# One core, two encoder layers: three norms made by token, and the entry of gated linear attention in another order

## The chip, the cores and the metric

The kernel runs on one core of one Trainium2 chip. The metric is the device time of one execution in microseconds (us): the median of a few runs. PE is the engine that multiplies matrices (TensorE), with PEld its weight loads; DVE is VectorE, ACT is ScalarE, POOL is GpSimd, and SP issues most of the DMAs.

## The reference, cut to what matters

Two layers run on 512 prompt tokens and 32 sample tokens, D = 1024, all fp32. Layer 1, and the two places that matter here:

```python
def _rms_norm(x, g):
    return x * rsqrt(mean(x * x, axis=-1) + 1e-6) * g

# each layer
hn = _rms_norm(x, norm_mix_g) * (1.0 + sc1) + sh1      # sc, sh, g from c @ w_mod
x  = x + g1 * mixer(hn)
hn = _rms_norm(x, norm_ffn_g) * (1.0 + sc2) + sh2
x  = x + g2 * swiglu(hn)

# mixer of layer 1
gq, gk, gv, glr, gr, u, o_pre, i_pre, f_pre = split(hn @ c_w_in)
log_alpha = log_sigmoid(glr @ gla_w_gate + gla_b_gate) / 16     # glr has 16 columns
# GLA, 4 heads, in chunks of 64 tokens, cum = cumsum(log_alpha) in a chunk:
att = (q * exp(cum - ref)) @ (k * exp(ref - cum)).T             # causal
o   = att @ v + (q * exp(cum)) @ S
S   = exp(last) * S + (k * exp(last - cum)).T @ v
# mLSTM, 4 heads: gates i_pre + b, log_sigmoid(f_pre + b), one row of tokens a head
```

There are four such norms and a final one: q = 0 ahead of layer 0's mixer, 1 ahead of its feed-forward part (FFN), 2 ahead of layer 1's mixer, 3 ahead of its FFN.

## The kernel before

**Layout.** Activations lie feature by token: `residual` (X) is 128 partitions x 8 tiles x 544 tokens. Everything stays in SBUF; weights are streamed. A dense projection makes one output tile of 128 features x 544 tokens. For each of 8 contraction tiles k, `product` (L604) issues six matmuls of 272 columns: weight-high x data-high, weight-high x data-low and weight-low x data-high, two halves each, so a projection is 48 matmuls into one of two PSUM tiles, the "ring". A weight tile (512 KB) comes by a DMA of SP; ACT makes its high part (`hi_of`, L415) and DVE the low part (`lo_of`, L420), which PE waits for. `project_two` runs two projections over the same data, tile k by tile k, so that PE can follow a norm as its tiles come.

**Order.** Nothing is scheduled by a program: each engine has one list of instructions written by hand, and semaphores stand between them. `hi_of` and `lo_of` stand at chosen places in these lists, and what stands ahead of them delays them. A ring tile is reused in the order of `Turn` numbers.

**A norm (q = 1, 2, 3).** During the output projection ahead of it ACT squares each finished tile of X (`square`, L630) and DVE adds the squares up over the 8 tiles (`add_square`, L640) in NR, 128 x 544. After the last, `norm_pe` multiplies NR by a matrix of ones (L621, 128 x 544 into a ring tile), so that every partition has the sum of each token; ACT takes Ln and Exp (L646, L648) and DVE makes a Newton step (L686 to L692), all on 128 x 544. Then for each tile DVE multiplies X, gain and the reciprocal root (`norm_tile`, L669 and L671), ACT adds the shift and makes the high part (L654, L655), and DVE makes the low part (L700). PE starts the next projections on the first tile: `project_two` ahead of the FFNs, and for q = 2 the single projection of the small columns (`W_SM`: glr, i_pre, f_pre).

**Entry of GLA.** After W_SM, `small_act` copies glr and the rows of the mLSTM gates from the ring (L1500 to L1502). PE multiplies glr by `gla_w_gate` (L1263) into ring tiles, one for each of two pairs of heads (`R_G`, i = 0, 1). ACT and DVE make log_alpha from each (ACT L1514 to L1517; DVE L1788, L1792) and its running sum `CUM` (scan, L1793). Ahead of that, on both, stand the mLSTM's gate rows (ACT L1508 to L1510; DVE L1769 to L1783, 4 x 544). Since the ring has two tiles, PE's next projection, the first of the twelve GLA items, waits for L1788 of i = 0. `gla_factors` (DVE L1836, L1837; ACT L1537 to L1543) are the exponentials; keys (DVE L1843, L1845), queries (L1860) and values (ACT L1564) are multiplied from the ring, transposed by token through the banks `core_j` (J) and `core_k` (K) (L772, L773), and then come the heads' scores (L1295), states and outputs. The heads share PE with the later items; head n takes items 3n+3 to 3n+5.

Of the kernel before, what the change touches and what calls it, by code (L numbers as in the profile page):

```python
# [159 lines left out]
def encoder(nc, t, out):  # L160

    with ExitStack() as ctx:
# [17 lines left out]
        EPSC = sb("eps_column", [P, 1])  # L180
        ROWS = sb("param_rows", [P, 4, P])
# [82 lines left out]
        CR, LC = EQ1, EK4  # L264
        Q1, Q3 = [area(T), area(T)], [area(T), area(T)]
        EL = area(2, 16)
        VG = area(T)
        K4T, VTG, AG = area(NB + 1, P), area(NB + 1, P), area(NB + 1, P)
        SG8 = area(8, P)
        SG0, SGN, SGF = area(P), area(P), area(P)  # L270

        mark[0] = layer1
        WGATE, GLR = area(2 * P), area(T)
        MASK64, MASKR = area(T), area(T)
        GA, GX = area(T), area(T)
# [37 lines left out]
        EPS_ROWS, EPS_COLS = [J[:, 0, :], K[:, 0, :]], [J[:, 1, 192:200], K[:, 1, 192:200]]  # L313
        NORM_BUF = [TMP[:, 0, :], TMP[:, 1, :], NV[:, :], NT[:, :]]
# [14 lines left out]
        s_cols, s_cs, s_cth = sem("columns_ready"), sem("silu_c_ready"), sem("silu_c_tanh_ready")  # L329
        s_sq, s_add, s_squ = sem("squared"), sem("square_added"), sem("squares_summed")  # L330
# [52 lines left out]
        R_N1 = take(1)  # L383
        R_FFN0 = take(3 * KD + 2 * sum(FFN_CUTS))
        R_N2, R_SM, R_G = take(1), take(1), take(2)
        R_GLA = take(2 * 6)
        R_ML = take(HEADS * 4)
        R_OUT1, R_N3 = take(KD), take(1)
# [228 lines left out]
        def norm_pe(pe, q, p):  # L617
            pe.wait_ge(s_free[p.slot], p.before)
            pe.wait_ge(s_add, KD * (q + 1))
            for half in range(2):  # L620
                mm = pe.matmul(PS[p.slot][:, half, 0:HALF], ONES[:, :], NR[:, half * HALF:(half + 1) * HALF],  # L621
                               start=True, stop=True)
            mm.then_inc(s_squ, 1)
# [18 lines left out]
        def norm_act(act, q, p):  # L642
            if not q:
                act.preload_act_table_set("natural_log_exp_and_others")
            act.wait_ge(s_squ, q + 1)
            act.activation(pair(NR), ring(p), ACT.Ln, bias=EPSC[:, 0:1], scale=1.0 / D).then_inc(s_ln, 1)  # L646
            act.wait_ge(s_ln, q + 1)
            act.activation(NR[:, :], NR[:, :], ACT.Exp, scale=-0.5).then_inc(s_r0, 1)  # L648
# [14 lines left out]
        def norm_tile(dve, q, k):  # L663
# [4 lines left out]
            dst = NORM_BUF[k % 4]  # L668
# [206 lines left out]
        def out_act(act, w, p=0, q=None, last=False, ready=False):  # L875
# [19 lines left out]
            if last:  # L895
                step(n, True)
# [1702 lines left out]
```

## Time and profile before

| | |
|---|---|
| median of 3 runs | 1537.5 us (1537.2 to 1539.61) |
| the profiled execution | 1538.78 us |
| its span in the trace | 1537.2 us |
| PE busy | 1428.2 us, 93% |
| PE weight loads | 1353.7 us, 88% |
| DVE busy | 892.0 us, 58% |
| ACT busy | 508.9 us, 33% |
| POOL busy | 127.5 us, 8% |
| share of the chain that ended last | PE 75%, DVE 11%, ACT 7%, issue 4%, DMA 2% |

Busy time says how full an engine is, and the chain what the end waited for. The span is 1.58 us less than the time of the same execution, which lies around it. Line numbers are those of the kernel before unless a later kernel is named.

### The profile page before, as it was taken

The page shows a single profiled execution, that of the slowest core. Times are in us where ns is not written, and L with a number is a line of the kernel's source. Part 1 is how long each engine was busy: PE and PEld are TensorE (multiplying, and loading weights), DVE is VectorE, ACT ScalarE, POOL GpSimd, SP SyncE. Part 2 cuts the span into 40 slices and gives each one's busy share as a digit, 9 for nine tenths or more (in the row PEclk, how much of TensorE's full clock was granted, in tenths as well). Part 3 has the DMA queues.
Part 4 walks back from the last instruction along what each step waited for, and adds up shares of the span by engine and source line. Part 5 has one row for each costly group of instructions (what it writes and reads, how often), then busy time and mean ns, then how long its engine had stood idle before and what let it go on. Part 6 is the DMA issues. An engine that isn't in the chain of part 4 may idle for free.

```text
span 1537.2 us, 28543 instructions
## 1 busy us (share of the span) xinstructions
PE 1428.2 (93%) x11003; PEld 1353.7 (88%) x11003; DVE 892.0 (58%) x1613; ACT 508.9 (33%) x755; POOL 127.5 (8%) x149
## 2 busy tenths in 40 slices
PE   6899999969999999999679999987799999999997
PEld 4789898869999999999669897876699999999997
DVE  4565675578876885587764556664553433333344
ACT  4254345232222221222443334533332212222233
POOL 0000000002211220021000000000001101100100
PEclk9899999989999999999879899988899999999999
DMA  9443343325554554353222213221213223232222
GB/s 327 155 131 117 124 145 113 125 68 170 173 152 138 165 165 137 97 169 101 49 57 56 67 32 91 78 61 32 82 55 93 85 86 87 88 95 83 82 75 80
DMA packets 231853, 164.67 MB, mean 107 GB/s; under 512 B 9990, under 2 KB 218568, under 8 KB 231636
## 3 DMA queue, kind: packets, MB, share of 16 engines
q1 hardware_dynamic: 219716, 120.57, 26.8%
q0 software_dynamic: 11744, 42.75, 8.3%
q8 instruction: 64, 1.05, 0.3%
q14 instruction: 25, 0.20, 0.0%
q10 hardware_dynamic: 304, 0.10, 0.0%
HBM read 159.80 MB, written 3.60 MB: 106 GB/s over the span
## 4 chain that ended last, share of the span: by engine, by line
PE 75%; DVE 11%; ACT 7%; issue 4%; DMA 2%; SPq 0%; DVEq 0%; ACTq 0%; POOLq 0%
PE ring L604 67%; ACT weight_high L415 1%; DVE weight_low L420 1%; PE core_j L532 1%; DMA weight_raw<-in_c_w_in 1%; PE core_k L1317 1%; PE ring L2147 1%; PE ring L2229 1%; PE core_j L482 1%; DVE norm_rstd L614 1%; DVE norm_step L612 1%; PE core_k L1320 0%; DVE norm_step L611 0%; DVE normed_low L700 0%; DVE residual L710 0%
## 5 line engine op out<-in xcount | busy, mean ns | idle before, releaser
L604 PE MATMUL ring<-normed_high,weight_high 128*128 128x272 f32 x2128 | 454.7, 295 | 38.0 <-DVE normed_low L700 24.9
L604 PE MATMUL ring<-normed_high,weight_low 128*128 128x272 f32 x2128 | 446.2, 292 | 0.0
L604 PE MATMUL ring<-normed_low,weight_high 128*128 128x272 f32 x2128 | 445.4, 291 | 0.0
L604 PEld LDWEIGHTS ring<-normed_high,weight_high 128*128 128x128 f32 x2128 | 340.6, 192 | 49.0 <-issue 39.9
L604 PEld LDWEIGHTS ring<-normed_low,weight_high 128*128 128x128 f32 x2128 | 341.0, 192 | 0.0
L604 PEld LDWEIGHTS ring<-normed_high,weight_low 128*128 128x128 f32 x2128 | 338.9, 192 | 0.0
L420 DVE TENSOR_TENSOR weight_low<-weight_raw,weight_high 128x1024 fp32r<-128x1024 f32 x197 | 257.5, 1308 | 71.1 <-ACT weight_high L415 69.6
L415 ACT ACTIVATE weight_high<-weight_raw 128x1024 fp32r<-128x1024 f32 x197 | 206.8, 1050 | 164.7 <-PE ring L604 152.3
L604 PE MATMUL ring<-mixed_high,weight_high 128*128 128x272 f32 x960 | 203.6, 294 | 18.3 <-DVE weight_low L420 7.7
L604 PE MATMUL ring<-mixed_high,weight_low 128*128 128x272 f32 x960 | 200.7, 291 | 0.0
L604 PE MATMUL ring<-mixed_low,weight_high 128*128 128x272 f32 x960 | 199.9, 290 | 0.0
L604 PEld LDWEIGHTS ring<-mixed_high,weight_high 128*128 128x128 f32 x960 | 152.6, 191 | 22.3 <-DVE mixed_low L1994 7.6
L464 DVE SCALAR_TENSOR_TENSOR mixer_area<-mod_weight,silu_c,mixer_area 128x256 f32<-128x256 f32 x336 | 157.7, 529 | 0.0
L604 PEld LDWEIGHTS ring<-mixed_low,weight_high 128*128 128x128 f32 x960 | 152.9, 191 | 0.0
L604 PEld LDWEIGHTS ring<-mixed_high,weight_low 128*128 128x128 f32 x960 | 151.9, 191 | 0.0
L710 DVE SCALAR_TENSOR_TENSOR residual<-ring,modulation,residual 128x32 f32 (+5 forms) x192 | 66.2, 401 | 142.5 <-PE ring L604 142.5
L911 ACT ACTIVATE mixed_high<-norm_temp 128x544 f32 (+1 forms) x44 | 29.1, 661 | 232.1 <-DVE norm_temp L1094 232.1
L966 POOL TENSOR_TENSOR mixed_low<-norm_temp,mixed_high 128x544 f32 (+1 forms) x44 | 62.7, 1426 | 441.9 <-ACT mixed_high L911 441.7
L908 ACT ACTIVATE norm_temp<-ring 128x544 f32<-128x544 f32 x44 | 27.6, 627 | 169.7 <-PE ring L604 169.7
L1084 DVE SCALAR_TENSOR_TENSOR norm_value<-norm_temp,ring 128x544 f32<-128x544 f32 x44 | 31.7, 721 | 88.3 <-ACT norm_temp L908 88.3
L1094 DVE SCALAR_TENSOR_TENSOR norm_temp<-norm_value,ring 128x544 f32<-128x544 f32 x44 | 31.7, 721 | 82.7 <-PE ring L604 82.7
L446 POOL DMA_DIRECT2D mod_weight<-in_w_mod x48 | 36.5, 760 | 324.0 <-DVE mixer_area L464 294.7
(403 smaller groups left out, 1166.9 us busy)
## 6 DMA issues: line engine op xcount, KB each, us to landing
weight_raw<-in_w_ffn_in SPq DMA_DIRECT2D x88, 512.0 KB, 3.7
mod_weight<-in_w_mod POOLq DMA_DIRECT2D x48, 512.0 KB, 4.2
mod_weight<-in_w_mod POOLq DMA_DIRECT2D x16, 1024.0 KB, 5.5
weight_raw<-in_w_ffn_out SPq DMA_DIRECT2D x32, 512.0 KB, 3.7
weight_raw<-in_a_w_in SPq DMA_DIRECT2D x24, 512.0 KB, 3.9
weight_raw<-in_c_w_in SPq DMA_DIRECT2D x20, 512.0 KB, 3.9
mixer_area<-in_w_mod SPq DMA_DIRECT2D x8, 1024.0 KB, 8.8
weight_raw<-in_w_ffn_out SPq DMA_DIRECT2D x16, 384.0 KB, 3.2
```

Of the source, the lines that this page charges most:

```text
L415: act.activation(WH[n.slot][:], RAW[n.slot][:], ACT.Copy).then_inc(s_hi, 1)
L420: dve.tensor_tensor(WL[n.slot][:], RAW[n.slot][:], WH[n.slot][:].bitcast(F32), ALU.subtract).then_inc(s_lo, 1)
L446: pool.dma_start(MW[:, 4 * half:4 * half + 4, :], t["w_mod"][1].rearrange("(k p) m -> p k m", p=P)[:, 4 * half:4 * half + 4, ds(g() * 2 * ...
L464: ins = dve.scalar_tensor_tensor(out=acc[:, c, :], in0=w, scalar=x, in1=acc[:, c, :], op0=ALU.mult, op1=ALU.add)
L482: mm = pe.matmul(SUMPS[32 * j:32 * j + 32], PICK[:, 31 - n:63 - n], ACC[slot][:, c, s * P:(s + 1) * P], start=(n == 0), stop=(n == MOD_TIL ...
L604: last = pe.matmul(PS[p.slot][:, half, 0:HALF], w[n.slot][:, k, :], x[:, k, half * HALF:(half + 1) * HALF], start=(k == 0 and w is WH and ...
L710: ins = dve.scalar_tensor_tensor(out=X[:, m, lo:hi], in0=PS[p.slot][:, half, a:a + hi - lo], scalar=MOD[:, gate + m, g:g + 1], in1=X[:, m, ...
L908: act.activation(pair(TMP[:, 0, :]), ring(Turn(p, 0, 2, i)), ACT.Tanh, scale=0.5).then_inc(s_fth, 1)
L911: act.activation(GH[:, i, :], TMP[:, 1, :], ACT.Copy).then_inc(s_gah, 1)
L966: pool.tensor_tensor(GL[:, i, :], TMP[:, 1, :], GH[:, i, :].bitcast(F32), ALU.subtract).then_inc(s_glf, 1)
L1084: dve.scalar_tensor_tensor(out=pair(NV), in0=pair(TMP[:, 0, :]), scalar=1.0, in1=ring(gi), op0=ALU.add, op1=ALU.mult).then_inc(s_free[gi.s ...
L1094: dve.scalar_tensor_tensor(out=pair(TMP[:, 1, :]), in0=pair(NV), scalar=0.5, in1=ring(ui), op0=ALU.mult, op1=ALU.mult).then_inc(s_free[ui. ...
```

## The change

**Norms q = 1, 2, 3.** The sums of squares are made by token. `norm_pe` now takes the squares as the stationary operand, in five blocks of 128 tokens, against a 128 x 5 part of `block_pick` (one column of ones): five small matmuls over NR, which holds seven tiles, and five over the last tile's squares, which DVE no longer adds. The result is 128 tokens x 5 in core_j. Ln, Exp and the Newton step run on 128 x 5, and six matmuls against parts of the identity (five for q = 2) spread the root over all partitions into core_k, from where the tiles read it. For q = 1 and 3, ACT makes X times gain ahead of time (`gained`, two instructions a tile, in the output projection, tile 7's after `norm_act`), and DVE's tile is one `tensor_tensor`. `norm_gain` moves to the start of the output projection. For q = 2, `hi_of` and `lo_of` of the first GLA weight stand ahead of the norm.

**Entry of GLA.** The small columns and the first item go through `project_two`. Items stand in another order in the first pair: value, key, query, and then as before. The products with `gla_w_gate` go to core_j and core_k, not to the ring. On ACT and DVE the gate rows move behind: the logarithms (`rows_log`) behind the first pair's factors, `gate_rows` on DVE and `gate_tokens` on PE into head 0, and the two exponentials (`rows_exp`) into head 1. One ACT_TABLE_LOAD goes. POOL's memsets lie in other memory and wait for nothing here.

The diff, cut to its core:

```diff
+        DECAY_PS = (J[:, :, 0:HALF], K[:, :, 0:HALF])
+        KEY_ITEM, QUERY_ITEM, VALUE_ITEM = (1, 6), (2, 7), (0, 4, 8, 10)
...
+        SUMS5, RSTD_PS = J[:, 0, 0:NB + 1], K[:, :, 0:HALF]
+        TOKEN_BLOCKS = (0, P, 2 * P, 3 * P, T - P)
...
+        def norm_sums(pe, src, first):
+            for b, a in enumerate(TOKEN_BLOCKS):
+                mm = pe.matmul(SUMS5, src[:, a:a + P], PICK5[:, NB - b:2 * NB + 1 - b], start=first and b == 0,
+                               stop=not first and b == NB)
+            return mm
+        def norm_pe(pe, q):
+            pe.wait_ge(s_add, KD * (q + 1) - 1)
+            norm_sums(pe, NR, True)
+            pe.wait_ge(s_sq, KD * (q + 1))
+            norm_sums(pe, TMP[:, 1, :], False).then_inc(s_squ, 1)
+            pe.wait_ge(s_r0, 2 * q + 1)
+            tail = P - TS
+            if q == 2:
+                cuts = [(0, b * P, b, 0, P) for b in range(NB)] + [(1, 0, NB, tail, P)]
+            else:
+                m = HALF - 2 * P
+                cuts = [(0, 0, 0, 0, P), (0, P, 1, 0, P), (0, 2 * P, 2, 0, m),
+                        (1, 0, 2, m, P), (1, P - m, 3, 0, P), (1, 2 * P - m, NB, tail, P)]
+            for half, at, b, lo, hi in cuts:
+                mm = pe.matmul(K[:, half, at:at + hi - lo], R5[:, b:b + 1].to_broadcast([P, P]), IDENT[:, lo:hi],
                                start=True, stop=True)
...
+        def gained(act, q, k):
+            for a, b, g in ((0, TP, 0), (TP, T, 1)):
+                ins = act.activation(XG[:, k, a:b], X[:, k, a:b], ACT.Copy, scale=GAIN[:, ds(k, 1), g])
+            ins.then_inc(s_xg, 1)
...
+            if q in (1, 3):
+                dve.wait_ge(s_xg, KD * (q // 2) + k + 1)
+                dve.tensor_tensor(pair(dst), pair(XG[:, k, :]), RSTD_PS, ALU.mult).then_inc(s_hf, 1)
+                return
...
+            dve.sem_inc(s_add, 1)
+            st.done(dve.tensor_scalar(V5, SUMS5, 1.0 / D, EPS, ALU.mult, ALU.add))
+            dve.wait_ge(s_r0, 2 * q)
+            st.done(dve.tensor_tensor(T5, R5, R5, ALU.mult))
+            st.done(dve.tensor_tensor(T5, T5, V5, ALU.mult))
+            st.done(dve.tensor_scalar(T5, T5, -0.5, 1.5, ALU.mult, ALU.add))
...
+                    if q in (1, 3) and not (final and j):
+                        gained(act, q, 2 * i + j)
...
+            kq = [lambda: i * P + C_GK, lambda: i * P + C_GQ]
+            v = [lambda: i * 2 * P + C_GV]
+            return (kq + v if i else v + kq) + [lambda: i * 2 * P + C_GR, lambda: i * 2 * P + C_GV + P,
+                                                lambda: i * 2 * P + C_GR + P]
...
-            project(pe, Turn(W_SM), Turn(R_SM), normed=2 * KD)
+            project_two(pe, W_SM, R_SM, 2 * KD)
             pe.wait_ge(s_wg, 16)
             pe.wait_ge(s_rows1, 1)
             for i in range(2):
-                p = Turn(R_G, i)
-                pe.wait_ge(s_free[p.slot], p.before)
                 for half in range(2):
-                    mm = pe.matmul(PS[p.slot][:, half, 0:HALF], WGATE[0:16, i * P:(i + 1) * P],
+                    mm = pe.matmul(DECAY_PS[i][:, half, :], WGATE[0:16, i * P:(i + 1) * P],
                                    GLR[0:16, half * HALF:(half + 1) * HALF], start=True, stop=True)
                 mm.then_inc(s_gp, 1)
-            project(pe, Turn(W_GLA), Turn(R_GLA))
...
+            item(2)
+            pe.wait_ge(s_cum, 2)
             keys(0)
...
+                if n == 0:
+                    gate_tokens(pe)
...
+            act.activation(pair(GLR)[0:16], small[0:16], ACT.Copy).then_inc(s_rows1, 1)
+            hi_of(act, Turn(W_GLA, 1))
+            st.add(act.activation(pair(RF)[0:HEADS], small[64:68], ACT.Copy))
+            act.activation(pair(RI)[0:HEADS], small[32:36], ACT.Copy).then_inc(s_free[Turn(R_SM).slot], 1)
...
+            values(0)
+            decay_act(act, st, 0)
+            hi_of(act, w(2))
+            decay_act(act, st, 1)
             gla_factors_act(act, st, 0)
-            hi_of(act, w(2))
+            rows_log(act, st)
+            hi_of(act, w(3))
...
+                    gate_by_token(act, st)
+                if n == 1:
+                    rows_exp(act)
...
-            norm_act(act, 2, Turn(R_N2))
+            hi_of(act, Turn(W_GLA))
+            norm_act(act, 2)
...
+            lo_of(dve, Turn(W_GLA, 1))
+            dve.wait_ge(s_rows1, 2)
             dve.wait_ge(s_small, 32)
             st.add(dve.tensor_scalar(RI[H4], RI[H4], IF_BIAS[:, 0:1], None, ALU.add))
             dve.tensor_scalar(RF[H4], RF[H4], IF_BIAS[:, 1:2], None, ALU.add).then_inc(s_rabs, 1)
-            lo_of(dve, Turn(W_GLA, 1))
+            decay_dve(dve, st, 0)
+            gla_factors_dve(dve, st, 0)
+            lo_of(dve, Turn(W_GLA, 2))
...
+                    gate_rows(dve, st)
```

ScalarE at the entry of GLA, before (L415 is `hi_of`; `mixer_area<-ring 16x544` copies glr; L1508 to L1510 are the gate rows' logarithms; L1514 to L1517 make the decays of the first pair):

```order
L1500 ACTIVATE mixer_area<-ring 16x544
L1501 ACTIVATE mixer_area<-ring 4x544
L1502 ACTIVATE mixer_area<-ring 4x544
L415 ACTIVATE weight_high<-weight_raw 128x1024
L1507 ACT_TABLE_LOAD
L1508 ACTIVATE mixer_area<-mixer_area 4x544
L1509 ACTIVATE mixer_area<-mixer_area 4x544
L1510 ACTIVATE mixer_area<-mixer_area,ones 4x544
L1514 ACTIVATE mixer_area<-ring,param_columns 128x544
L1516 ACTIVATE mixer_area<-mixer_area 128x544
L1517 ACTIVATE mixer_area<-mixer_area,ones 128x544
```

The same place after (L423 is `hi_of`, L1551 copies glr, L1613 the values, L1542 to L1545 make the decays of one pair):

```order
L1551 ACTIVATE mixer_area<-ring 16x544
L423 ACTIVATE weight_high<-weight_raw 128x1024
L1553 ACTIVATE mixer_area<-ring 4x544
L1554 ACTIVATE mixer_area<-ring 4x544
L1613 ACTIVATE mixer_area<-ring 128x544
L1542 ACTIVATE mixer_area<-core_j,param_columns 128x544
L1544 ACTIVATE mixer_area<-mixer_area 128x544
L1545 ACTIVATE mixer_area<-mixer_area,ones 128x544
L423 ACTIVATE weight_high<-weight_raw 128x1024
L1542 ACTIVATE mixer_area<-core_k,param_columns 128x544
L1544 ACTIVATE mixer_area<-mixer_area 128x544
L1545 ACTIVATE mixer_area<-mixer_area,ones 128x544
```

The gate rows and the table load are gone from ahead of the decays, and the value copy and the weights of items 1 and 2 stand between.

TensorE at the norm ahead of layer 1's FFN, before (L621 is the product with ones; the L604 rows behind it begin the joint projection of the FFN's first two tiles):

```order
L604 MATMUL ring<-mixed_low,weight_high 128x272 x2
L604 MATMUL ring<-mixed_high,weight_low 128x272 x2
L1470 REGISTER_ALU
L1470 COMPARE_AND_BRANCH
L621 MATMUL ring<-norm_rstd,ones 128x272 x2
L604 MATMUL ring<-normed_high,weight_high 128x272 x2
L604 MATMUL ring<-normed_low,weight_high 128x272 x2
L604 MATMUL ring<-normed_high,weight_low 128x272 x2
```

and after (L627 are the sums of squares over NR and over the last tile, L645 the spread):

```order
L1514 COMPARE_AND_BRANCH
L627 MATMUL core_j<-block_pick,norm_rstd 128x5 x5
L627 MATMUL core_j<-block_pick,norm_temp 128x5 x5
L645 MATMUL core_k<-constants,norm_rstd 128x128 x2
L645 MATMUL core_k<-constants,norm_rstd 128x16
L645 MATMUL core_k<-constants,norm_rstd 128x112
L645 MATMUL core_k<-constants,norm_rstd 128x128
L645 MATMUL core_k<-constants,norm_rstd 128x32
L612 MATMUL ring<-normed_high,weight_high 128x272 x2
L612 MATMUL ring<-normed_low,weight_high 128x272 x2
L612 MATMUL ring<-normed_high,weight_low 128x272 x2
```

One product of 128 x 544 in two halves has become ten with 5 columns and then, behind a wait for the Newton step, six that spread the root.

ScalarE at the start of layer 0's output projection, before (L2310 belongs to the last head, L630 is a square, L415 the next weight's high part):

```order
L2310 ACTIVATE mixed_high<-mixer_area 128x544
L890 ACT_TABLE_LOAD
L630 ACTIVATE norm_temp<-residual 128x544
L415 ACTIVATE weight_high<-weight_raw 128x1024
L630 ACTIVATE norm_temp<-residual 128x544
```

and after (L654 is the square, L669 is `gained`, L928 and the rows under it the loop's head, L423 `hi_of`):

```order
L654 ACTIVATE norm_temp<-residual 128x544
L669 ACTIVATE mixer_area<-residual,norm_gain 128x512
L669 ACTIVATE mixer_area<-residual,norm_gain 128x32
L928 UNCONDITIONAL_BRANCH
L928 ISA
L422 ISA
L423 ACTIVATE weight_high<-weight_raw 128x1024
L652 REGISTER_ALU
```

Between the first tile's square and the high part of the next weight now stand the two multiplications by the gain.

## Rows read from the trace of the kernel before

**Rows 1.** Waits of TensorE: what for, us in total, times, longest.

```profile
PE ring L604 <- DVE normed_low L700: 24.9, 8, 7.4
...
PE ring L604 <- DVE mixer_area L1788: 7.2, 1, 7.2
```

**Rows 2.** Timeline, norm ahead of the second FFN: start, us, engine, operation [idle before].

```profile
1102.01 0.66 ACT L630 ACTIVATE norm_temp<-residual 128x544 f32 x1 [4.42 <-DVE residual L710]
...
1103.64 1.23 DVE L420 TENSOR_TENSOR weight_low<-weight_raw,weight_high 128x1024 fp32r<-128x1024 f32 x1 [0.22 <-ACT weight_high L415]
...
1110.07 0.75 DVE L669 SCALAR_TENSOR_TENSOR norm_temp<-residual,norm_gain,norm_rstd 128x512 f32<-128x512 f32 x1
...
1113.12 0.79 PE L604 MATMUL ring<-normed_high,weight_high 128*128 128x272 f32 x2 [7.42 <-DVE normed_low L700]
...
1126.54 0.63 ACT L908 ACTIVATE norm_temp<-ring 128x544 f32<-128x544 f32 x1 [2.22 <-PE ring L604]
```

**Rows 3.** The other two norms, same view: last square, first tile.

```profile
316.42 0.66 ACT L630 ACTIVATE norm_temp<-residual 128x544 f32 x1 [4.46 <-DVE residual L710]
...
323.98 0.75 DVE L669 SCALAR_TENSOR_TENSOR norm_temp<-residual,norm_gain,norm_rstd 128x512 f32<-128x512 f32 x1
...
748.33 0.66 ACT L630 ACTIVATE norm_temp<-residual 128x544 f32 x1 [2.91 <-DVE residual L710]
...
755.42 0.75 DVE L669 SCALAR_TENSOR_TENSOR norm_temp<-residual,norm_gain,norm_rstd 128x512 f32<-128x512 f32 x1
```

**Rows 4.** First norm of the program, by token already, same view.

```profile
21.91 0.17 DVE L2410 TENSOR_SCALAR norm_value<-norm_value 128x5 f32<-128x5 f32 x1
...
22.90 0.17 DVE L2415 TENSOR_TENSOR norm_rstd<-norm_rstd,norm_step 128x5 f32<-128x5 f32 x1
...
26.05 1.16 PE L2158 MATMUL ring<-constants,norm_rstd 128*128 128x128 f32 x8
```

**Rows 5.** Windows: stretch, us, busy PE, PEld, DVE, ACT, POOL, granted clock, DMA share, GB/s.

```profile
1103.50:1106.00 2.50, 2.13 (x4) 1.16 (x4) 1.31 (x2) 0.38 (x2) 0.00 (x0) 0.52 0.00 0
...
1113.00:1117.30 4.30, 4.18 (x18) 4.21 (x19) 4.30 (x11) 2.05 (x5) 0.00 (x0) 0.51 0.00 0
```

**Rows 6.** Timeline, entry of GLA.

```profile
758.47 0.57 PE L604 MATMUL ring<-normed_high,weight_high 128*128 128x272 f32 x1 [7.42 <-DVE normed_low L700]
...
777.18 0.71 DVE L1769 SCALAR_TENSOR_TENSOR mixer_area<-mixer_area 4x544 f32<-4x544 f32 x1 [2.29 <-ACT mixer_area L1510]
...
778.53 0.75 ACT L1517 ACTIVATE mixer_area<-mixer_area,ones 128x544 f32<-128x544 f32 x1
...
782.77 0.77 DVE L1788 TENSOR_SCALAR mixer_area<-ring,param_columns 128x544 f32<-128x544 f32 x1
...
784.34 1.29 DVE L1793 TENSOR_TENSOR_SCAN mixer_area<-mixer_area 128x544 f32<-128x544 f32 x1
...
794.43 0.66 ACT L1537 ACTIVATE mixer_area<-mixer_area 128x544 f32<-128x544 f32 x1 [1.22 <-DVE mixer_area L1837]
...
796.42 0.66 ACT L1543 ACTIVATE mixer_area<-mixer_area 128x544 f32<-128x544 f32 x1
...
799.75 2.75 DVE L1860 TENSOR_TENSOR mixer_area<-ring,mixer_area 64x544 f32<-64x544 f32 x4
...
808.66 0.52 PE L604 MATMUL ring<-normed_high,weight_high 128*128 128x272 f32 x2
```

**Rows 7.** Chain that ended last, one piece: start, us, what.

```profile
800.09 6.10 PE ring L604 x48
```

**Rows 8.** Timeline: a normed tile's high part; output projection's second tile; head 0's output.

```profile
756.37 0.72 ACT L654 ACTIVATE normed_high<-norm_temp,modulation 128x512 fp32r<-128x512 f32 x1 [3.88 <-DVE norm_temp L671]
...
757.00 0.31 ACT L655 ACTIVATE normed_high<-norm_temp,modulation 128x32 fp32r<-128x32 f32 x1
...
1062.73 0.59 PE L604 MATMUL ring<-mixed_high,weight_high 128*128 128x272 f32 x1 [3.15 <-DVE weight_low L420]
...
847.73 0.66 ACT L1528 ACTIVATE mixed_high<-mixer_area 128x544 fp32r<-128x544 f32 x1 [0.61 <-DVE mixer_area L1007]
```

More of the change, by code:

```diff
@@ L640, in add_square, with norm_act @@
             dve.tensor_tensor(NR[:, :], NR[:, :], TMP[:, j, :], ALU.add).then_inc(s_add, 1)
[L642 to L646, printed above, removed]
+        def gained(act, q, k):
+            for a, b, g in ((0, TP, 0), (TP, T, 1)):
+                ins = act.activation(XG[:, k, a:b], X[:, k, a:b], ACT.Copy, scale=GAIN[:, ds(k, 1), g])
+            ins.then_inc(s_xg, 1)
+        def norm_act(act, q):
+            act.wait_ge(s_squ, 2 * q)
+            act.activation(R5, SUMS5, ACT.Ln, bias=EPSC[:, 0:1], scale=1.0 / D).then_inc(s_ln, 1)
             act.wait_ge(s_ln, q + 1)
-            act.activation(NR[:, :], NR[:, :], ACT.Exp, scale=-0.5).then_inc(s_r0, 1)
+            act.activation(R5, R5, ACT.Exp, scale=-0.5).then_inc(s_r0, 1)
         def norm_high(act, q, shift, first=0, end=KD):
@@ L877, in out_act, with step @@
             n = KD // 2 - (1 if last else 0)
-            def step(i, end, first=False):
+            def step(i, end, first=False, final=False):
                 for j in range(2):
@@ L892, in out_act @@
                 step(0, False, True)
-            with act.Fori(1 if ready else 0, n) as i:
+            with act.Fori(1 if ready else 0, n - 1 if ready else n) as i:
                 step(i, False)
+            if ready:
+                step(n - 1, False, final=True)
             if last:
@@ L1044, in out_dve @@
                 step(0, False, True)
-            if size == 4 or sums:
-                for i in range(n):
+            if size == 4 or sums or ready:
+                for i in range(1 if ready else 0, n):
                     step(i, False)
@@ L1061, in step @@
                     residual_dve(dve, Turn(W_OUT0, j, 2, i), Turn(R_OUT0, j, 2, i), 2 * KD, i * 2 + j)
-                    add_square(dve, 1, i * 2 + j, j)
+                    if not (end and j):
+                        add_square(dve, 1, i * 2 + j, j)
                 mod_read(dve, i + 20)
@@ L1492, in layer1_pe, with decay_act @@
                 mm.then_inc(s_yt, 1)
+        def decay_act(act, st, i):
+            act.wait_ge(s_gp, i + 1)
+            act.wait_ge(s_cum, i)
+            act.activation(pair(GA), DECAY_PS[i], ACT.Abs, bias=col2("gla_b_gate", i)).then_inc(s_gab, 1)
+            act.wait_ge(s_gab, i + 1)
+            st.done(act.activation(GA, GA, ACT.Exp, scale=-1.0))
+            act.activation(GA, GA, ACT.Ln, bias=ONES[:, 0:1]).then_inc(s_gln, 1)
         def small_act(act, st):
-            hi_of(act, Turn(W_GLA))
             act.wait_ge(s_used, W_SM + 1)
@@ L1510, in small_act, with rows_exp @@
             act.activation(RA[0:HEADS], RA[0:HEADS], ACT.Ln, bias=ONES[0:HEADS, 0:1]).then_inc(s_rln, 1)
-            for i in range(2):
-                act.wait_ge(s_gp, i + 1)
-                act.wait_ge(s_cum, i)
-                act.activation(pair(GA), ring(Turn(R_G, i)), ACT.Abs, bias=col2("gla_b_gate", i)).then_inc(s_gab, 1)
-                act.wait_ge(s_gab, i + 1)
-                st.done(act.activation(GA, GA, ACT.Exp, scale=-1.0))
-                act.activation(GA, GA, ACT.Ln, bias=ONES[:, 0:1]).then_inc(s_gln, 1)
+        def rows_exp(act):
             act.wait_ge(s_rwin, 1)
```

159 lines of the change are left out of this document (75 added, 84 removed).

## Prediction, made before the changed kernel ran

> **What bounds the kernel now.** I read the page first: TensorE is busy 93% of the span and makes 75% of the chain that ended last, DVE 11% and ACT 7% of it. So the change can win only where TensorE stands still, and lose only where it adds to what TensorE waits for. The list of TensorE's waits names both places. It waits 24.9 us in 8 waits for the low part of a norm's first tiles, up to 7.4 us at once, and once 7.2 us for L1788, the operation that frees a ring tile at the entry of GLA [rows 1]. The timeline shows how a norm fills its gap: last square, next weight's low part (L420), first tile (L669), and TensorE 3.05 us after that tile begins (1110.07 to 1113.12) [rows 2]. The other two norms have the same form, 7.56 and 7.09 us from last square to first tile [rows 3]. The windows show the granted clock: 0.52 in the gap, 0.51 in the 4.3 us after the restart, that is the lower level of 1.2 GHz after several idle microseconds [rows 5]. At the entry, the gate rows occupy DVE from 777.18 to 782.77, while the first pair's decay had left ACT at 779.28, and only then does L1788 run [rows 6]. From TensorE's start on the small columns (758.47) to the start of item 3 (808.66) 50.2 us pass [rows 6]. I make the sum against the profiled execution, 1538.8 us, which is 1.3 over the median of 1537.5.
>
> **The norms.** Removed: a product of 128 x 544, Ln, Exp and Newton step of 128 x 544, DVE's last addition. Added: ten products of 5 columns, the same steps on 128 x 5, a spread of six products (five for q = 2). The Newton steps on 128 x 5 exist in the program's first norm: from 21.91 to 23.07, 1.16 us, its wait for Exp included [rows 4]. A product of 128 columns in fp32 leaves two records; four of them took 1.16 us, 0.145 a record [rows 4]. The spread has twelve records, 1.7 us (ten, 1.45, for q = 2), if the clock is high, and twice that at the lower level. What starts the chain now is DVE, which is in order: the next weight's low part stands ahead of the Newton steps. The sums take under 1.5 us at the high level (ten records), so Ln on 128 x 5 is done at about the time when that low part ends, and stays free.
> For q = 3: low part ends 1104.9, Newton 1106.1, spread 1107.85 (high) or 1109.55 (low); before, 1110.07 [rows 2]: 2.2 or 0.5 saved. For q = 1 the low part begins 1.63 us after the square, as in [rows 2], and ends at 319.3: first tile 322.25 or 323.95 against 323.98 [rows 3], 1.7 or 0.0 saved. For q = 2 ACT now makes the next high part (1.05) behind the square, which ends at 748.99, then DVE the low part (1.23) and the gain (0.17): 751.55, first tile 754.25 or 755.7 against 755.42 [rows 3], 1.2 saved or 0.3 lost. The tile of q = 1 and 3 is one operation of about 0.75 us and not two of 0.75 and 0.25 that overlap, 0.2 each. Both ends: 5.5 us saved at the high level, 0.6 at the low one. In [rows 5] the clock has fallen by 1103.5, 3 us into the gap, so part of the sums and the spread meet the low one, yet the small products come earlier than that and keep TensorE from standing idle in one piece. I take the middle, **3.0 saved**.
> The Trainium skill, "TensorE: Matmul & The Clock Gate", section "Back-to-back issue gap", gives about 81 ns for a sustained pair of weight load and matmul of 128 columns. By that, an estimate from the page, twelve records take 0.97 us and all sums and spreads some 2 us less, and the whole change would save about 17.7. The row of this kernel says 0.145, and it is the same operation, so the sum stays with it.
>
> **Gained.** Fourteen of the sixteen pairs of gain operations on ACT lie beside products (a projection lasts 6.1 us [rows 7], and ACT is at 33%). Those of tile 0 don't: ACT is in order, and they stand between the first square and the high part of the next weight, on whose low part TensorE waits (3.15 us idle at 1062.73 [rows 8]). Two such operations take from 756.37 to 757.31, 0.95 [rows 8]. Tile 7's pair stands behind Exp, hidden beside the Newton steps. Cost: 0.95 at q = 1 and at q = 3, **-1.9**. If the others were not covered it would be 0.95 each; the cover is several us wide, so the low end is -1.9 too.
>
> **The entry.** I follow all engines from E, the end of the joint projection of the small columns and the value item. At the second FFN such a projection is through its first tile 13.4 us after the start [rows 2]; the second tile's last six products (0.127 each [rows 7]) make 14.1.
> ACT: copy of glr to E, high part of item 1 to +0.95, two copies of the gate rows to +2.2, values to +2.8, decay of pair 0 to +5.0 (three passes, 2.2 from 777.1 to 779.28 [rows 6]), high part of item 2 to +6.0.
> DVE: low part of item 1 to +2.2, two biases to +3.2, then with the decay's subtraction (0.75) and the scan (1.29 [rows 6]) cum of pair 0 at +7.05; factors to +8.6 (four operations, the large ones like L669's 0.75 [rows 2]); low part of item 2 to +9.8; decay of pair 1, which ACT makes to +9.3, to +12.75; keys to +14.2.
> ACT again: six factor passes, 2.65 (794.43 to 797.08 [rows 6]), to +11.95; gate logarithms, three passes, 2.1, to +14.1; high part of item 3 to +15.15. DVE: low part of item 3 to +16.45, queries (2.75 [rows 6]) to +19.2. TensorE: item 1 from +2.25 to +8.4, item 2 from +9.85 to +15.95, transposes to +17.5, scores from +19.3 to +20.45, item 3 at +20.5. Start to item 3 is 14.1 + 20.5 = 34.6 against 50.2: **15.6 saved**. The waits that end last there are DVE's, so the 0.127 a product of TensorE don't bound it: 1.45 us stand between item 1 and 2, and 1.8 between transposes and scores. The table load that goes (ahead of the decays before) is in the 50.2 already.
> What the moved parts cost where they go: gate_rows is 5.6 us of DVE [rows 6] in head 0. Going on with the same list (items 3 and 4, 6.1 us each [rows 7], bring TensorE to E + 33), it ends at about E + 28.3, before DVE is wanted for the states and 2.7 us before the outputs, an estimate. So it is hidden; without that cover it would cost up to 5.6. The five small transposes of gate_tokens, two records of less than 0.145 each, cost TensorE less than 1.5 and, since each has 4 rows, I take **-0.5**. rows_exp, two passes of near 0.65, 1.2 us, stands in head 1 ahead of the high part of head 0's output, which ACT awaits with 0.61 idle [rows 8]; what is over is late for DVE's low part and for TensorE behind it: **-0.57**.
> SP's loads change by one item order and lose one wait; a weight is asked for when an earlier low part is done, several us ahead. Nothing.
>
> **Sum.** 3.0 - 1.9 + 15.6 - 0.5 - 0.57 = 15.7 saved. Own time 1538.8 - 15.7 = 1523.1; as a median, 1537.5 - 15.7 = **1521.8**. With the norms' ends, 13.2 to 18.1 saved.
>
> **Rivals.**
> A, the sum as it stands, 1519.5 to 1524.5.
> B, the clock stays high: with the gap broken by small products and shorter, the restarts run at 2.4 GHz. For it: nothing in the gap before resembles ten products. Against: TensorE still idles for the Newton steps, and before, one product in the gap ran at 0.52 [rows 5]. The restart's first 4.3 us have 18 records at 0.232 [rows 5]; at 0.127 each is 0.105 cheaper, 1.9 us a norm. At two of them and the spread's high level, some 20.5 saved: about 1517.
> C, a later wait in the entry: item 2, the keys or the queries come later than my list, since each hangs on three engines, or the first restart is low and items 1 and 2 run at 0.232. 48 products at 0.105 more are 5.0, of which 1.45 lie in the wait. With the norms at their low end too, some 10 saved: about 1527.
> D, the change moves nothing: TensorE has another wait right behind for what was removed, for example the states in head 0 behind gate_rows. Against: both waits are on TensorE's own list [rows 1], and the products of head 0 behind them aren't moved. 1537.5.
> E, slower: with the entry in short pieces, TensorE's clock is low in it and in head 0. A product then costs 0.105 more. It decides from (15.7 + 3.3 of waits that hide some) / 0.105 = 181 products on. With items 1 to 5, 240 products, the loss is 25.2 - 3.3 = 21.9 and the time 1537.5 + 6.2 = 1543.7. Against: after the restart at 1113 the first tile's 90 products take 13.4 us [rows 2], 18 of them the first 4.3 [rows 5], so the other 72 take 0.127 each, the high level's price; and so do those at 800.09, which stand between waits [rows 7].
>
> **Chances.** A 0.60, B 0.15, C 0.19, D 0.02, E 0.04. A measurement of this kernel tells about 0.2% (3 us) from no change. A, B and C are faster, 0.94; same 0.02; slower 0.04. The range takes A whole and most of B and C: 1517 to 1526.
>
> **What would show it.** Norm 3: Newton chain of 1.2 us starting when the next weight's low part ends, spread of 1.7 to 3.4 us, first tile 0.5 to 2.2 us sooner after the last square. Gained: TensorE's restart for the output projection's second tile 0.95 later against the square. Entry: 34.6 us from the joint projection's start to item 3, waits of about 2.2, 1.5 and 1.8 us in it, none of 7 us; gate_rows beside head 0's products, with no wait behind them. Wrong it would be if the granted clock in items 1 and 2 stood near 0.5, if the states waited for DVE in head 0, or if a gap opened at the high part of head 0's output.

## The result: 0.5% faster, half of what was forecast

The changed kernel takes 1531.43 us, median of 8 runs (1527.19 to 1534.18), against 1539.18 for the kernel before, median of 8 (1537.2 to 1543.31). The ratio is 0.9951, 95% interval 0.9936 to 0.9967: 5 to 10 us faster. Forecast were 15.7 us and 1517 to 1526. The profiled execution has a span of 1527.9 us, 9.3 under the one before.

TensorE's waits in the changed kernel (what for, us in total, times, longest):

```profile
PE ring L612 <- DVE weight_low L428: 14.8, 9, 3.7
...
PE ring L612 <- DVE normed_low L733: 9.2, 4, 3.1
...
PE core_k L645 <- DVE norm_rstd L725: 5.8, 3, 2.2
```

The two waits of [rows 1] are gone as forecast: 24.9 us for the first normed tiles are 9.2 plus 5.8 ahead of the spread, and the 7.2 us at the ring have no counterpart. And yet TensorE's busy time on the page rose from 1428.2 us to 1440.5. The small products of the norms are a part of that. Another part is products that took longer: of its busy time 97.3 us lie where the granted clock is at its lower level, against 83.6 before, and a product takes 0.232 us there [rows 5] and 0.127 at the high level [rows 7]. That is some 7 us of the 12. To see where, I cut both traces at the same points of the program: squares, TensorE's restarts after the norms, item 3 of GLA, the first product of the mLSTM. The length of each piece in us:

| piece | before | changed | saved |
|---|---|---|---|
| start to first square, layer 0 | 272.53 | 272.94 | -0.4 |
| first to last square, layer 0 | 43.89 | 46.14 | -2.25 |
| last square to TensorE's restart, q = 1 | 10.61 | 9.46 | 1.15 |
| to last square ahead of q = 2 | 421.30 | 420.86 | 0.4 |
| to restart, q = 2 | 10.14 | 9.56 | 0.6 |
| small columns to item 3 | 50.19 | 34.38 | 15.8 |
| item 3 to mLSTM ("heads") | 114.30 | 116.74 | -2.4 |
| mLSTM to first square, layer 1 | 136.78 | 139.98 | -3.2 |
| first to last square, layer 1 | 42.27 | 44.00 | -1.7 |
| last square to restart, q = 3 | 11.11 | 9.46 | 1.65 |
| to the end | 424.08 | 424.38 | -0.3 |

The sum is 9.3. The norms and the entry bring what the prediction said. What it lacked lies in the four pieces with a minus of more than 1 us. These are single traces; how far a piece differs in a second trace of the same code is told further down.

The norm ahead of the first FFN, changed kernel, for [rows 3]; timeline first (start, us, engine, operation):

```profile
321.86 0.16 DVE L720 TENSOR_SCALAR norm_value<-core_j 128x5 f32<-128x5 f32 x1
...
322.66 0.17 DVE L725 TENSOR_TENSOR norm_rstd<-norm_rstd,norm_step 128x5 f32<-128x5 f32 x1
322.88 2.77 PE L645 MATMUL core_k<-constants,norm_rstd 128*128 128x128 f32 x12 [1.81 <-DVE norm_rstd L725]
```

and the window of the spread (columns as in [rows 5]):

```profile
322.90:325.60 2.70, 2.70 (x12) 2.61 (x12) 0.00 (x0) 0.00 (x0) 0.00 (x0) 0.50 0.87 263
```

(For q = 3 the spread takes the same 2.77, from 1097.86.) The Newton steps take 0.97 us and the spread 0.225 to 0.23 a record, because the granted clock is 0.50 there: the lower of the two levels, 1.2 GHz. At 0.145, the price of [rows 4], it would be 1.7.

The entry, for [rows 6], as a timeline:

```profile
777.29 0.75 ACT L1545 ACTIVATE mixer_area<-mixer_area,ones 128x544 f32<-128x544 f32 x1
...
781.57 1.22 DVE L428 TENSOR_TENSOR weight_low<-weight_raw,weight_high 128x1024 fp32r<-128x1024 f32 x1
...
784.35 1.29 DVE L1835 TENSOR_TENSOR_SCAN mixer_area<-mixer_area 128x544 f32<-128x544 f32 x1
```

With the joint projection ending at E = 773.0, the first decay is forecast for E + 5.0 and ends at 778.04, item 2's low part for E + 9.8 (782.79), the second scan, with which the second pair's decay is done, for E + 12.75 (785.64). At these three places the list of the prediction holds within 0.2 us.

### The profile page after: what moved, and what is told of

Same layout as the page of the kernel before. It is cut to its first block, busy times and chain, and to the rows that moved or that the text cites. A ratio compares the mean times of both kernels' runs of the same rounds, so it can differ in the third digit from the quotient of the medians.

```text
span 1527.9 us, 28680 instructions
## 1 busy us (share of the span) xinstructions
PE 1440.5 (94%) x11085; PEld 1369.7 (90%) x11085; DVE 879.4 (58%) x1594; ACT 516.5 (34%) x786; POOL 127.3 (8%) x152
## 4 chain that ended last, share of the span: by engine, by line
PE 78%; DVE 9%; ACT 6%; issue 3%; DMA 2%; SPq 0%; DVEq 0%; ACTq 0%; POOLq 0%
PE ring L612 68%; ACT weight_high L423 1%; DVE weight_low L428 1%; PE core_j L540 1%; DMA weight_raw<-in_c_w_in 1%; PE core_k L1357 1%; PE ring L2213 1%; PE ring L2295 1%; PE core_j L490 1%; PE core_k L645 1%; PE core_k L1360 1%; DVE residual L743 0%; DVE norm_rstd L622 0%; DVE norm_step L620 0%; PE core_j L900 0%
## 5 line engine op out<-in xcount | busy, mean ns | idle before, releaser
L423 ACT ACTIVATE weight_high<-weight_raw 128x1024 fp32r<-128x1024 f32 x197 | 206.6, 1049 | 165.2 <-PE ring L612 152.2
L743 DVE SCALAR_TENSOR_TENSOR residual<-ring,modulation,residual 128x272 f32 (+5 forms) x192 | 66.2, 401 | 134.9 <-PE ring L612 134.9
```

Of the source, the lines that this page charges most:

```text
L423: act.activation(WH[n.slot][:], RAW[n.slot][:], ACT.Copy).then_inc(s_hi, 1)
L743: ins = dve.scalar_tensor_tensor(out=X[:, m, lo:hi], in0=PS[p.slot][:, half, a:a + hi - lo], scalar=MOD[:, gate + m, g:g + 1], in1=X[:, m, ...
```

## Experiments

Beside the changed kernel's 1531.4 us stand kernels that ran on other chips at other hours. The kernel before took 1538.8 to 1539.7 there (medians), so the ratios are what can be compared.

Two theories stood against each other for the time given back. **One: the clock.** TensorE's granted clock falls when it idles and stays low for a while at work; which products meet the low level depends on when the waits fall, so the same work costs more or less after any shift. **Two: the moved work.** The gate rows, exponentials and gain operations, put elsewhere, delay the heads and the mLSTM in every execution.

### The parts by themselves

The kernel before with the entry's edits alone:

```diff
+            project_two(pe, W_SM, R_SM, 2 * KD)
...
         def layer1_act(act):
+            hi_of(act, Turn(W_GLA))
             norm_act(act, 2, Turn(R_N2))
```

> The kernel before with the entry's part of the change alone (joint projection, order, decay products in the core's banks, gate rows moved), norms as before. Both theories: TensorE's start on the small columns to item 3 takes 34.4 us as in the changed kernel (50.2 before). Theory 1, the granted clock: what was given back behind the entry (1.5 us in item 3, 3.5 us in the mLSTM) is time at the lower clock that falls differently with every shift, so the mLSTM's stretch, 139.8 us before and 143.8 in the changed kernel, may be anything from 138 to 146, and the time 9 to 17 us under before. Theory 2, the moved gate rows and exponentials make the heads and the mLSTM later: the stretch is 143 to 144 again and the time 10 us under before.

And with the norms' edits alone, where small_pe and small_act are those of before:

```diff
-            norm_pe(pe, 2, Turn(R_N2))
+            norm_pe(pe, 2)
...
+                    if q in (1, 3) and not (final and j):
+                        gained(act, q, 2 * i + j)
```

> The kernel before with the norms' part of the change alone (sums by token, spread, gained), entry as before. Both theories: last square to first normed tile 0.9 to 1.9 us shorter at q = 1 and 3, the output projections 0.6 to 2.3 us longer for the gained tile 0, in sum 0 to 2 us under before at the end. Theory 1: the mLSTM's stretch moves from 139.8 by up to 4 us either way though nothing in it or ahead of it in layer 1 is changed. Theory 2: it stays within 0.6 us of 139.8.

### The gain operations

Moved behind the next weight's high part:

```diff
                         hi_of(act, Turn(w, j + 1, 2, i))
+                    if q in (1, 3) and not (first and j == 0):
+                        gained(act, q, 2 * i + j - 1)
                     if q is not None:
                         square(act, q, 2 * i + j, Turn(p, j, 2, i), j)
-                    if q in (1, 3) and not (final and j):
-                        gained(act, q, 2 * i + j)
```

> The changed kernel with each pair of gain operations behind the high part of the next weight instead of ahead of it. If tile 0's pair on the path is what makes the output projections longer: the restarts at the second tile come 0.95 us sooner against the square, and in layer 0 the clock then stays high, 2.2 us in all; in layer 1 about 0.6 to 1.8; time 2 to 4 us under the changed kernel. Rival, the pair is covered and the longer projections are the clock's alone: no change, within 1 us.

And left out, with the gain applied in the tile as for q = 2:

```diff
-            if q in (1, 3):
-                dve.wait_ge(s_xg, KD * (q // 2) + k + 1)
-                dve.tensor_tensor(pair(dst), pair(XG[:, k, :]), RSTD_PS, ALU.mult).then_inc(s_hf, 1)
-                return
...
-            if q == 2:
+            if q:
                 cuts = [(0, b * P, b, 0, P) for b in range(NB)] + [(1, 0, NB, tail, P)]
```

> The changed kernel without the gain operations on ScalarE; the tiles of q = 1 and 3 are two scalar_tensor_tensor that read the spread root, as for q = 2. Same as with the pair moved behind: 2 to 4 us under the changed kernel, less 0.2 us at each of two norms for the longer first tile. Rival: the one-operation tile is worth more than that, since VectorE paces the joint projection; then it is no faster than the changed kernel.

What the four showed, beside the changed kernel:

| | time, us | ratio to before, interval | squares, layer 0 | heads | mLSTM to tile 1 of the output projection |
|---|---|---|---|---|---|
| before | 1539.2 | | 43.89 | 114.30 | 139.77 |
| changed | 1531.4 | 0.9951, 0.9936 to 0.9967 | 46.14 | 116.74 | 143.80 |
| entry alone | 1527.0 | 0.9920, 0.9892 to 0.9949 | 43.89 | 116.46 | 139.79 |
| norms alone | 1541.2 | 1.0009, 0.9993 to 1.0025 | 46.16 | 112.72 | 145.18 |
| gained late | 1527.4 | 0.9931, 0.9906 to 0.9957 | 43.80 | 116.72 | 142.29 |
| no gained | 1526.8 | 0.9924, 0.9896 to 0.9952 | 43.80 | 116.69 | 139.29 |

The entry alone has the whole gain, and the norms alone are no gain at all, though their gaps are shorter. That the moved rows lengthen the mLSTM (theory two) is refuted twice: with them alone the stretch is 139.79, as before, and without them, in norms alone, it is the longest. At 145.18 it moved by 5.4 us, more than the 4 that theory one had allowed, and the kernel is not the 0 to 2 us faster that both had expected.

In these traces the gain operations cost 2.3 us in layer 0's output projection where they stand ahead of the high part, and nothing behind it. Here the timeline of the changed kernel and then that of gained late, at the first square:

```profile
272.94 0.66 ACT L654 ACTIVATE norm_temp<-residual 128x544 f32<-128x544 f32 x1 [1.94 <-DVE residual L743]
273.50 0.92 ACT L669 ACTIVATE mixer_area<-residual,norm_gain 128x512 f32<-128x512 f32 x2
...
274.33 1.04 ACT L423 ACTIVATE weight_high<-weight_raw 128x1024 fp32r<-128x1024 f32 x1
```

```profile
274.56 0.66 ACT L654 ACTIVATE norm_temp<-residual 128x544 f32<-128x544 f32 x1 [1.85 <-DVE residual L743]
275.13 1.04 ACT L423 ACTIVATE weight_high<-weight_raw 128x1024 fp32r<-128x1024 f32 x1
...
276.07 0.92 ACT L669 ACTIVATE mixer_area<-residual,norm_gain 128x512 f32<-128x512 f32 x2
```

The high part comes 1.39 us after the square, against 0.57: 0.8 us, near the 0.95 of the prediction. The other 1.5 us are the clock. Windows of the products behind the restart, changed and then gained late:

```profile
278.50:281.50 3.00, 3.00 (x15) 3.00 (x15) 2.21 (x4) 1.60 (x3) 0.00 (x0) 0.50 1.04 352
```

```profile
278.00:283.00 5.00, 5.00 (x42) 5.00 (x41) 2.63 (x6) 2.43 (x4) 0.07 (x1) 1.00 0.84 283
```

In the changed kernel the clock falls after TensorE is at work again, and 15 records take 3 us. That the longer wait brings this fall is not shown. Of all 14 traces of this document, the six with the gain operations ahead take 46.12 to 46.16 us for this projection; of the eight without, five take 43.80 to 43.89, but three take 45.24 to 45.33 (the kernel before in its second trace, and no gained with 8 and with 16 products added behind this place), and in these three the clock is low there too. So the operations cost 0.8 us by themselves, and the other 1.5 come and go without them, though with them they came every time.

Gained late is about 4 us under the changed kernel by the medians, and the two output projections come to as much (2.3 and 44.00 - 42.04 = 2.0); but the intervals of the two ratios overlap, and the changed kernel run again (further down) took 1529.7, so 2 to 4 is what can be said. No gained is not told apart from gained late; its first tile of two operations costs nothing that shows.

### The same work, shifted

Products whose result is overwritten, at full clock in layer 0's FFN:

```diff
+                    if group is not None:
...
+                        for _ in range(8):
+                            pe.matmul(PS[Turn(p).slot][:, 0, 0:HALF], WH[Turn(w).slot][:, 0, :], HNH[:, 0, 0:HALF],
+                                      start=True, stop=True)
                     for j in range(2):
                         project(pe, Turn(w, j), Turn(p, j))
```

> The changed kernel with 8 products of 272 columns repeated at full clock in layer 0's FFN (their result is overwritten): all that follows is the same work, about 1.0 us later. If the mLSTM's stretch (139.8 before, 143.8 in the changed kernel) depends on where the clock's changes fall, it moves from 143.8 by 1 to 4 us in either direction, and the time by something other than +1.0. If it comes from what the kernel does, it stays within 0.5 us of 143.8 and the time is 1.0 us more.

> The same with 16 products, about 2.0 us later. By the clock: again another mLSTM stretch, and another head stretch (116.7). By the work: 143.8 and 116.7 within 0.5, time 2.0 us more.

> The kernel without gained (mLSTM stretch 139.3), 8 products later. By the clock: some stretch of 138 to 146. If instead the gain operations themselves lengthen the mLSTM (the three kernels with them have 142.3 to 145.2, the three without 139.3 to 139.8), it stays at 139.3 to 139.8.

> The same with 16 products. By the clock: a stretch that differs from 139.3 by 1 to 5 us in this run or the one with 8. By the gain operations: 139.3 to 139.8 in both.

The products stand in two parts of the FFN, so there are twice as many as those texts say; the shift, from the first restart to the last square ahead of q = 2, was 3.5 us with 8 and 3.8 with 16 (changed kernel), 3.0 and 3.4 (no gained). Sixteen products of 0.127 us are only 2.0: with 8, another 1.5 us come from the output projection ahead of q = 2, where the clock now falls (34.29 us against 32.76).

| | time, us | heads | mLSTM to tile 1 |
|---|---|---|---|
| changed | 1531.4 | 116.74 | 143.80 |
| changed, 8 | 1530.6 | 116.73 | 140.82 |
| changed, 16 | 1531.0 | 116.51 | 140.49 |
| no gained | 1526.8 | 116.69 | 139.29 |
| no gained, 8 | 1530.4 | 116.66 | 140.22 |
| no gained, 16 | 1531.4 | 116.50 | 140.29 |

With 3.5 us more ahead of it, the changed kernel is not measurably slower: the mLSTM took 3.0 us less, though nothing in it was edited. Without gained the stretch moved by only 0.9 and 1.0, the other way; that is at the lower edge of the 1 to 5 us expected by the clock, and outside the 139.3 to 139.8 expected if the gain operations made it.

In the list of waits TensorE's four waits for DVE in this stretch come to 8.8 us in both kernels. They are not the same waits, though, and neither is the clock. These are the windows of its first 6.5 us, in the changed kernel, in the shifted one, and in the changed kernel run once more unchanged:

```profile
909.50:916.00 6.50, 5.92 (x10) 3.04 (x11) 1.68 (x6) 2.65 (x8) 0.61 (x1) 0.51 0.66 175
```

```profile
913.80:920.30 6.50, 6.50 (x34) 4.18 (x35) 2.35 (x10) 3.41 (x9) 0.00 (x0) 1.00 0.70 177
```

```profile
911.00:917.50 6.50, 6.44 (x33) 4.31 (x34) 2.35 (x9) 3.53 (x11) 0.10 (x1) 1.00 0.62 177
```

TensorE gets through 10 records at the low clock in the first, and 34 and 33 at the high one in the others. That looks like the cause and is not: the third is the code of the first, its stretch is 143.60 all the same, and the slow start is made up later, in shorter waits. To see where the 3 us lie, take the four heads of the mLSTM one by one, each from its first product to that of the next, the last one to tile 1 of the output projection. In brackets stands how long the granted clock was at its lower level, and "landing" is the time from the issue of the weight's DMA, on which ScalarE waits early in the head, to its landing:

| | head 0 | landing | head 1 | head 2 | landing | head 3 to tile 1 |
|---|---|---|---|---|---|---|
| before | 29.87 (3.1) | 5.33 | 29.76 (0) | 30.98 (3.4) | 5.19 | 49.16 |
| before, again | 28.68 (0) | 5.51 | 32.84 (6.8) | 31.19 (3.4) | 5.39 | 47.49 |
| entry alone | 28.54 (0) | 5.36 | 32.84 (6.8) | 31.20 (3.4) | 5.43 | 47.21 |
| norms alone | 33.00 (6.8) | 6.86 | 31.36 (3.4) | 31.44 (3.4) | 5.65 | 49.38 |
| changed | 31.45 (6.4) | 6.71 | 31.23 (3.4) | 33.35 (6.8) | 6.25 | 47.77 |
| changed, again | 31.17 (3.4) | 6.45 | 31.57 (3.4) | 32.87 (6.8) | 5.58 | 47.99 |
| changed, 8 | 31.27 (3.4) | 6.54 | 31.11 (3.4) | 30.88 (3.4) | 5.07 | 47.56 |

The three microseconds lie in head 2 (2.5) and not at the start (0.2). In all 14 traces, heads 0 to 2 take 28.4 to 29.8 us where the clock is never low (7 heads), 29.9 to 31.6 with 3.1 to 3.4 us of low clock (28 heads), and 31.4 to 33.4 with 6.4 to 6.8 (7 heads). But the clock is not all that differs. In head 2 of the changed kernel the weight landed 1.2 us later after its issue, ScalarE and then TensorE waited longer for it, and TensorE had stood idle for over 2 us when the low clock came. The timeline of these two waits, changed and then shifted:

```profile
981.73 1.06 ACT L423 ACTIVATE weight_high<-weight_raw 128x1024 fp32r<-128x1024 f32 x1 [3.41 <-DMA weight_raw<-in_c_w_in]
...
992.07 1.22 PE L1455 MATMUL core_j<-mixer_area 32*128 32x256 f32 x2 [2.88 <-DVE mixer_area L2015]
```

```profile
983.85 1.06 ACT L423 ACTIVATE weight_high<-weight_raw 128x1024 fp32r<-128x1024 f32 x1 [2.23 <-DMA weight_raw<-in_c_w_in]
...
994.19 0.69 PE L1461 MATMUL core_j<-mixer_area 32*128 32x256 f32 x2 [1.70 <-DVE mixer_area L2021]
```

So 1.2 of the 2.5 us are the wait, and the rest is work at the low clock, 0.5 in L1455 and 0.8 in the projection behind it. The chain shows that projection whole, changed and then shifted:

```profile
993.29 8.52 PE ring L612 x48
```

```profile
994.88 7.74 PE ring L612 x48
```

No run holds the landing or the clock by itself, so which of the two would shorten the head without the other stays open, and so is why the landing differs.

The shift also refutes a third theory, that the gain operations lengthen the mLSTM: the three kernels with them had the three longest stretches, but shifted, the one with them is at 140.8.

### The same code again, and products in the norms' gaps

Both kernels once more, unchanged:

> The changed kernel once more, unchanged. By the clock theory the mLSTM's stretch differs from 143.8 between two executions of the same code, anywhere in 139 to 145; by any theory on the code it is 143.8 within 0.5.

> The kernel before once more, unchanged. By the clock theory its mLSTM stretch is somewhere in 139 to 145 (139.8 in the first trace); by a theory on the code 139.8 within 0.5.

The changed kernel took 1529.7 us, the one before 1540.4. The stretches were 143.60 and 140.20, against 143.80 and 139.77. So my expectation missed: the sum of the stretch did not wander. With two traces of each code that is a hint and no more, since what it is made of did: before, head 1 went from 29.76 to 32.84 and the last part from 49.16 to 47.49. Other pieces of the kernel before wandered too: layer 0's output projection 43.89 and 45.24, layer 1's 42.27 and 43.48, and the gap at q = 3 11.11 and 10.13. In the changed kernel these three repeated within 0.01.

Last, products that nothing reads in the norms' gaps, so that TensorE idles less, in the changed kernel and in the one without gained (the diff shows what both have in common):

```diff
+        def warm(pe, q, n):
+            p = Turn((None, R_FFN0, R_SM, R_FFN1)[q])
+            pe.wait_ge(s_free[p.slot], p.before)
+            for _ in range(n):
+                pe.matmul(PS[p.slot][:, 0, 0:P], ONES[:, :], IDENT, start=True, stop=True)
...
             norm_sums(pe, TMP[:, 1, :], False).then_inc(s_squ, 1)
+            warm(pe, q, 5)
...
             mm.then_inc(s_squ, 1)
+            warm(pe, q, 9)
```

> The changed kernel with products that nothing reads in the norms' gaps of TensorE: five of 128 columns behind the sums, nine behind the spread, into the ring tile that the next projection overwrites. If idling is what lowers the clock, the granted clock stays at 1.00 through the gap, the spread takes 1.5 to 1.7 us (2.3 to 2.8 before), the joint projection 12.2 (14.1), so 2.5 to 3 us at each of three norms, 7 to 9 in all. If the clock falls for another reason, the spread and the restart stay as they are and the fillers cost 0 to 2 us.

> The same fillers in the kernel without gained: 7 to 9 us under its 1526.8, if the fillers hold the clock, and the fastest of all kernels here; else no faster than it.

| | time, us | ratio to before, interval | norm gaps, q = 1, 2, 3 | small columns to item 3 | heads | mLSTM to tile 1 |
|---|---|---|---|---|---|---|
| changed | 1531.4 | 0.9951, 0.9936 to 0.9967 | 9.46, 9.56, 9.46 | 34.38 | 116.74 | 143.80 |
| warm | 1519.0 | 0.9864, 0.9825 to 0.9903 | 9.99, 9.34, 10.01 | 33.38 | 114.68 | 136.73 |
| no gained, warm | 1515.4 | 0.9842, 0.9818 to 0.9866 | 9.21, 9.22, 8.94 | 33.38 | 114.62 | 138.67 |

One of the four executions of warm took 7754.7 us, and nothing on record says why. The ratio leaves it out; the median counts it, and is 1518.8 without it.

The gain is larger than expected, and not where I expected it. The clock still falls in the gaps (in warm the spread takes 2.77, 2.12 and 2.77 us), the gaps of q = 1 and 3 are longer there, not shorter, and the joint projection of q = 1 takes 12.3 us for 14.2. But some of what comes behind meets the high level: item 3, whose 48 products took 7.7 us in the changed kernel, takes 6.2, and the mLSTM takes 7 us less, with no low clock in heads 0 and 1 (28.39 and 29.57). In the kernel without gained the fillers are worth as much, 1526.8 to 1515.4, but there the mLSTM gives only 0.6 of it. So the fillers' gain is shown on both kernels, and where it lands is another matter each time. Item 3 in the changed kernel and then in the warm one:

```profile
793.41 7.74 PE ring L612 x48
```

```profile
794.08 6.22 PE ring L612 x48
```

No gained, warm, is the fastest kernel here, 1.6% under the one before.

## Why the prediction was wrong, point by point

**The entry, 15.6 saved**: right, 15.8, with the waits and the scan where the list had them. The gate rows on DVE were hidden, and neither TensorE's waits nor entry alone shows a cost of them.

**The norms, 3.0 saved**: right in sum, 1.15 + 0.6 + 1.65 = 3.4; against the second trace of the kernel before it is 2.7. The spread went at the low clock (2.34 to 2.77), nearer to the low bound, while the rest was a little faster. The 81 ns a pair of the Trainium skill ("TensorE: Matmul & The Clock Gate", "Back-to-back issue gap") isn't borne out by this operation: a record of the spread took 0.145 us in the first norm [rows 4] and 0.23 at a granted clock of 0.50, and the 17.7 us saved that it gave were further off than the 15.7.

**Gained, -1.9**: the place was right, the size was not: 2.25 in layer 0 and 1.7 in layer 1, 4.0 in sum. The first step that failed is "Cost: 0.95 at q = 1 and at q = 3", as if a wait cost only its own length. The operations did cost 0.8 in layer 0; behind them came 3 us of work at half clock, 1.5 more. Some of that is luck of the trace it is held against: beside the second trace of the kernel before the two are 0.9 and 0.5.

**Heads, -0.5 and -0.57**: measured -2.4. Of these 1.5 are item 3 at the low clock, in every trace with the new entry but the two with fillers. Rival C named this, but for items 1 and 2. The two moved pieces come to 0.8 (gate_tokens 0.4, rows_exp 0.36).

**What was not in the sum at all**: 3.2 us in the mLSTM. This is the second step that failed: the prediction took everything behind head 1 as moved without change, a term put at nothing without a reason. Heads 0 to 2 of the mLSTM had 16.6 us of low clock against 6.5 before and took 96.0 us against 90.6; head 3 and what follows gave 1.4 of it back. (That makes 4.0 up to tile 1 of the output projection, with the 0.8 of gained in it, and 3.2 up to the first square.) That it is no added work is shown: the same instructions took 3.0 us less with products added ahead. Nor is it the hour at which they start, since entry alone starts the mLSTM at 910.10, the changed kernel at 910.08, and the stretches are 139.79 and 143.80. What differs are the landing of a weight and the low clock, and the two come together. What decides where the clock falls within a stretch of work was not tried further and stays open.

Added up: gained cost 2.1 us more than forecast, the heads 1.4 and the mLSTM 3.2, the norms and the entry brought 0.6 more, and the pieces without a term lost 0.3; so 15.7 became 9.3.

Of the rivals, C was the nearest, with 10 saved at 1527, and it was too good by 4 us in the median. B's price does not come out of its own terms: 15.7, two restarts of 1.9 and the spread's 2.5 are 22.0 and not 20.5. The trace's own sum is 9.3 and the median's 7.7; both lie in the interval.

## What to carry to other kernels

Where TensorE's granted clock is below full for a part of the span (mean 0.961 here), a part of a gain of a few us can be lost in stretches that nobody edited. So compare two traces by pieces, leave some 3 us on each side of a sum for it, which is what a harmless shift moved here, take a second trace of both kernels, and try such a shift before a cause is named. A window at the low clock is not yet a cause: look whether the time lost there is still missing further on, and what the engine waited for before it, down to the DMA. Operations put ahead of the one that TensorE waits for cost their length and may cost more. And where TensorE has a gap, products that nobody reads may be worth more than a shorter gap.

## What was not expected of the hardware

In the changed kernel the mLSTM has the granted clock at 0.50 from 909.7 to 916.5, 960.9 to 964.3 and 991.6 to 998.4. In the same code run again it is at 1.00 in all of the first 6.5 us, and the stretch is as long. In layer 0's output projection it is low from 278.2 to 281.6, with TensorE at work throughout and its wait over before. The DMA of a weight, issued at the same place of head 2, landed after 5.07 us in one kernel and after 6.25 in another. And fourteen products that nothing reads, in each norm's gap, saved 11 to 12 us of the whole, of which the mLSTM, 150 us behind the last gap ahead of it, had 7 in one kernel and 0.6 in the other.
